# FFN1's first group: the second tile in three passes of high and low parts, plain row blocks first

**Profiler page.** The page is one execution under the profiler, slowest core; times in us unless marked ns, Lnnn a source line. Parts: engine busy times, 40 slices in busy tenths (PEclk is TensorE's granted clock), DMA queues, the critical chain, the costliest instruction groups (busy, mean ns, idle before and its releaser), DMA issues.

```text
span 733.4 us, 11249 instructions; the slowest of 8 cores (730.7 to 733.4 us)
## 1 busy us (share of the span) xinstructions
PE 723.5 (99%) x4342; PEld 659.0 (90%) x4342; DVE 608.8 (83%) x846; ACT 411.1 (56%) x573; POOL 40.4 (6%) x53
## 2 busy tenths in 40 slices
PE   8999999999999999999999999999999999999996
PEld 6789999999999999999999998999887776778884
DVE  4977889788878887888788989799669879799996
ACT  3544645563356325642564454551367886788885
POOL 0011011001100110011000000000000000000000
PEclk9999999999999999999999999999999999999999
DMA  8775876677667766875694774893229999999991
GB/s 250 213 144 114 203 164 136 160 181 148 146 155 192 144 141 152 201 146 117 168 222 106 225 192 148 236 316 116 75 55 318 325 337 318 331 318 322 334 323 64
DMA packets 48317, 145.84 MB, mean 199 GB/s; under 512 B 4616, under 2 KB 4744, under 8 KB 48008
## 3 DMA queue, kind: packets, MB, share of 16 engines
q1 hardware_dynamic: 38448, 111.95, 50.0%
q0 software_dynamic: 6480, 23.60, 18.2%
q10 hardware_dynamic: 3336, 9.59, 4.5%
HBM read 144.59 MB, written 3.15 MB: 201 GB/s over the span
## 4 chain that ended last, share of the span: by engine, by line
PE 93%; DVE 3%; ACT 1%; DMA 1%; issue 1%; SPq 0%; DVEq 0%; ACTq 0%
PE ps L785 27%; PE ps L787 27%; PE ps L786 27%; PE ps L1014 2%; PE ps L841 2%; PE ps L853 2%; DMA x<-x_in 1%; DVE w_lo L608 1%; PE ps L1270 1%; PE ps L1086 1%; ACT w_hi L1340 1%; PE ps L1154 1%; PE ps L1179 1%; PE ps L1216 0%; PE ps L1295 0%
## 5 line engine op out<-in xcount | busy, mean ns | idle before, releaser
L785 PE MATMUL ps<-s_hi,f_hi 128*128 128x320 f32 x560 | 174.0, 311 | 0.0
L787 PE MATMUL ps<-s_hi,f_lo 128*128 128x320 f32 x560 | 173.1, 309 | 0.0
L786 PE MATMUL ps<-s_lo,f_hi 128*128 128x320 f32 x560 | 173.0, 309 | 0.0
L1807 DVE TENSOR_TENSOR f_lo<-w_raw,f_hi 128x1024 fp32r<-128x1024 f32 x107 | 129.7, 1220 | 45.1 <-ACT f_hi L1349 44.9
L1349 ACT ACTIVATE f_hi<-w_raw 128x1024 fp32r<-128x1024 f32 x107 | 110.8, 1055 | 70.7 <-PE ps L787 40.3
L786 PEld LDWEIGHTS ps<-s_lo,f_hi 128*128 128x128 f32 x560 | 105.1, 188 | 0.1
L785 PEld LDWEIGHTS ps<-s_hi,f_hi 128*128 128x128 f32 x560 | 105.1, 188 | 0.1
L787 PEld LDWEIGHTS ps<-s_hi,f_lo 128*128 128x128 f32 x560 | 105.1, 188 | 0.0
L785 PE MATMUL ps<-d_hi,f_hi 128*128 128x320 f32 x312 | 96.5, 309 | 0.8 <-DVE x L1972 0.8
L608 DVE TENSOR_TENSOR w_lo<-w_raw,w_hi 128x1024 fp32r<-128x1024 f32 x75 | 90.6, 1222 | 8.1 <-ACT w_hi L1340 7.0
L787 PE MATMUL ps<-d_hi,f_lo 128*128 128x320 f32 x312 | 96.4, 309 | 0.0
(11 more groups left out here) (235 smaller groups left out, 1241.6 us busy)
## 6 DMA issues: line engine op xcount, KB each, us to landing
w_raw<-weights SPq DMA_DIRECT2D x152, 512.0 KB, 8.8
w_wide<-weights SPq DMA_DIRECT2D x54, 512.0 KB, 11.1
w_raw<-weights POOLq DMA_DIRECT2D x45, 512.0 KB, 8.7
x<-x_in SPq DMA_DIRECT2D x8, 320.0 KB, 8.8
bias_rows<-rel_ext ACTq DMA_DIRECT2D x4, 640.0 KB
bias<-bias_rows ACTq DMA_DIRECT2D x8, 320.0 KB, 7.6
gates<-b_gate ACTq DMA_DIRECT2D x1, 1536.0 KB, 9.1
w_raw<-weights SPq DMA_DIRECT2D x4, 256.0 KB, 8.2
```

The source lines that it names most:

```text
L785: nc.tensor.matmul(dst, sh, mh, start=start, stop=False, skip_group_check=chained)
L786: nc.tensor.matmul(dst, sh, ml, start=False, stop=False, skip_group_check=chained)
L787: return nc.tensor.matmul(dst, sl, mh, start=False, stop=stop, skip_group_check=chained)
L1807: nc.vector.tensor_tensor(f_lo[:, f_slot(p), :], whole_cut(p), f_hi[:, f_slot(p), :].bitcast(F32), ALU.subtract).then_inc(f_lo_done, 1)
```

**Starting point.**

| what | value |
|---|---|
| time, median of 3 runs | 737.79 us (736.59 to 738.21) |
| the profiled execution's own time | 735.24 us |
| span of its slowest core | 733.4 us |
| TensorE busy (PE) | 723.5 us, 99% |
| VectorE busy (DVE) | 608.8 us, 83% |
| ScalarE busy (ACT) | 411.1 us, 56% |
| granted TensorE clock, all cores | 0.998 to 0.999 |
| share of PE in the chain that ended last | 93% |

**Computes.**

```python
def rms_norm(x, g):
    xf = x.astype(jnp.float32)
    y = xf * lax.rsqrt(jnp.mean(xf * xf, axis=-1, keepdims=True) + EPS)
    return (y * g.astype(jnp.float32)).astype(x.dtype)

def swiglu_ffn(h, w_up, w_down):
    a, b = jnp.split(h @ w_up, 2, axis=-1)
    return (jax.nn.silu(a) * b) @ w_down

x = x + 0.5 * swiglu_ffn(rms_norm(x, ffn1_norm[l]), ffn1_w_up[l], ffn1_w_down[l])
```

**Change tried.** Unit 2 and unit 3 (the second tile's gate and value columns) get high and low parts, in slots 0 and 3 of the cuts, and up_direct takes three passes per product. The first half's products of both units come first. A row block "beside" is rounded and cut for it; the four plain row blocks are rounded and cut ahead of the row sums. VectorE's row sums move behind the first low parts. Units 2 and 3 give their place in w_raw free after their low part.

```diff
-ROW_PLAIN = {0: (0, 0), 2: (1, 0), 5: (1, 1)}
+BESIDE = ROWS
+ROW_PLAIN = {0: (0, 0), 2: (1, 0), 5: (1, 1), BESIDE: (0, 1)}
-DIRECT = ((0, 0), (0, 1), (1, 0), (1, 1), (2, 0), (2, 1), (3, 0), (3, 1))
+DIRECT = ((0, 0), (0, 1), (1, 0), (1, 1), (2, 0), (3, 0), (2, 1), (3, 1))
+PLAIN_DIRECT = 4
+DIRECT_ROWS = ((0, 2), (BESIDE, 5))
+DIRECT_SLOT = {2: 0, 3: 3}
-ROWS_AT = ((0, 0), (1, 0), (0, 1), (1, 1), (2, 0), (2, 1), (3, 0), (3, 1), (4, 0), (4, 1), (5, 0), (5, 1), (6, 0), (6, 1))
+ROWS_AT = tuple((m, chunk) for m in (0, 2, BESIDE, 5, 1, 3, 4, 6) for chunk in range(2))
+PLAIN_ROWS = 8
...
+        def row_parts(m):
+            return (b_hi, b_lo) if m == BESIDE else (s_hi[:, m], s_lo[:, m])
...
             def unit_used(f):
-                if f < 4:
+                if f in DIRECT_SLOT:
+                    sp.wait_ge(first_lo_done, f - 1)
+                elif f < 4:
...
             def up_direct(n):
                 s, half = DIRECT[n]
+                slot = DIRECT_SLOT[s]
+                pe.wait_ge(first_lo_done, s - 1)
                 if n == 6:
                     pe.wait_ge(rstd_done, 1)
-                if half == 0:
-                    f_raw_wait(pe, s)
                 for k in range(KT):
...
-                    mm = nc.tensor.matmul(bank(n)[:, 0:HN], w_raw[:, s, k * P:(k + 1) * P],
-                                          gained[:, k, half * HN:(half + 1) * HN], start=k == 0, stop=k == KT - 1)
+                    m = DIRECT_ROWS[half][k // (KT // 2)]
+                    if k % 2 == 0:
+                        row_lo_wait(pe, m, k % (KT // 2) // 2)
+                    hi, lo = row_parts(m)
+                    mm = step(bank(n)[:, 0:HN], both(f_hi, f_lo, ALL, slot, slice(k * P, (k + 1) * P)),
+                              both(hi, lo, ALL, k % (KT // 2)), k == 0, k == KT - 1)
...
ScalarE:
                     if p >= CUT:
                         act.wait_ge(f_used, cut_used(p - CUT))
+                    elif p >= 2:
+                        act.wait_ge(direct_done, DIRECT.index(({DIRECT_SLOT[u]: u for u in DIRECT_SLOT}[f_slot(p)], 1)) + 1)
...
+            def round_first(u):
+                f_raw_wait(act, u)
+                copy(f_hi[:, DIRECT_SLOT[u], :], f_raw(u), first_hi_done)
+
             first_squares(0)
-            round_rows_1(4)
+            round_rows_1(1)
             first_squares(1)
+            round_rows_1(1)
             first_squares(2)
             act.dma_start(params[:, KT:N_PAR], a["params"][:, KT:N_PAR]).then_inc(params_loaded, 16)
+            round_rows_1(1)
             first_squares(3)
+            round_rows_1(1)
+            round_first(2)
+            round_first(3)
             round_rows_1(4)
...
VectorE:
+            def first_low(u):
+                dve.wait_ge(first_hi_done, u - 1)
+                cut(f_lo[:, DIRECT_SLOT[u], :], f_raw(u), f_hi[:, DIRECT_SLOT[u], :], first_lo_done)
+
             dve.wait_ge(gain_loaded, 16)
-            gain_rows(0)
-            gain_rows(1)
-            sum_rows(1, range(1))
+            for k in range(4):
+                gain_rows(k)
             own_row_lo(1)
-            gain_rows(2)
-            own_row_lo(1)
-            gain_rows(3)
-            sum_rows(1, range(1, 2))
             gain_rows(4)
-            own_row_lo(1)
             add_first_squares(1)
             gain_rows(5)
             own_row_lo(1)
             gain_rows(6)
+            own_row_lo(1)
+            gain_rows(7)
             add_first_squares(2)
-            gain_rows(7)
-            sum_rows(3)
+            own_row_lo(1)
             add_first_squares(3)
             end_first_squares()
+            first_low(2)
+            first_low(3)
             own_row_lo(2)
-            sum_rows(4)
+            sum_rows(1)
             first_factors()
             own_row_lo(2)
-            sum_rows(6)
-            own_row_lo(2)
+            sum_rows(3)
             dve.wait_ge(rstd_done, 1)
             for n in range(4):
                 take_direct(n)
+            own_row_lo(2)
+            low_cuts(1)
+            take_direct(4)
             low_cuts(2)
+            take_direct(5)
             own_row_lo(2)
-            take_direct(4)
-            take_direct(5)
+            sum_rows(4)
+            sum_rows(6)
+            take_direct(6)
             low_cuts(CUT - 1)
-            take_direct(6)
             take_direct(7)
             own_row_lo(2)
             first_forms(0)
             first_difference(0)
+            own_row_lo(2)
```

More of the change, by code:

```diff
@@ L451, in program @@
         d_raw = into("d_raw", [P, UPS, 2, HN])
+        into = hid_region()
+        into("beside_rows", [P, 2, HN])
+        b_hi, b_lo = into("b_hi", [P, KT // 2, HN], F32R), into("b_lo", [P, KT // 2, HN], F32R)
         def hid_part(n):
@@ L533, in program @@
         f_hi_done, f_lo_done, f_used = sem("f_hi_done"), sem("f_lo_done"), sem("f_used")
+        first_hi_done, first_lo_done = sem("first_hi_done"), sem("first_lo_done")
         sum_landed = {j: sem(f"sum_landed{j}") for j in BY_DMA}
@@ L963, in _ @@
             up_first()
-            for n in range(4, len(DIRECT)):
+            for n in range(PLAIN_DIRECT, len(DIRECT)):
                 up_direct(n)
@@ L1422, in round_rows_1 @@
                         act.wait_ge(gained_done[ROW_PLAIN[m][0]], 2 * chunk + 2)
-                    copy(s_hi[:, m, 2 * chunk:2 * chunk + 2, :], whole_rows(m, chunk), s_hi_done)
+                    copy(row_parts(m)[0][:, 2 * chunk:2 * chunk + 2, :], whole_rows(m, chunk), s_hi_done)
                 rows_rounded[0] += count
+            def round_first(u):
+                f_raw_wait(act, u)
+                copy(f_hi[:, DIRECT_SLOT[u], :], f_raw(u), first_hi_done)
             first_squares(0)
-            round_rows_1(4)
+            round_rows_1(1)
             first_squares(1)
+            round_rows_1(1)
             first_squares(2)
             act.dma_start(params[:, KT:N_PAR], a["params"][:, KT:N_PAR]).then_inc(params_loaded, 16)
+            round_rows_1(1)
             first_squares(3)
+            round_rows_1(1)
+            round_first(2)
+            round_first(3)
             round_rows_1(4)
@@ L1470, in _ @@
             gate_silu(0, 0)
+            round_rows_1(2)
             round_cuts(CUT - 1)
+            gate_silu(0, 1)
             round_rows_1(2)
-            gate_silu(0, 1)
-            act.wait_ge(s_lo_done, len(ROWS_AT))
             for n, (kind, g, i) in enumerate(STEPS):
@@ L1482, in _ @@
                         gate_silu(g, i - (UPS - 2))
+                    if (g, i) == (1, 2):
+                        act.wait_ge(row_sum_done, 2 * len(ROW_SUMS))
+                        act.wait_ge(s_lo_done, PLAIN_ROWS)
                     if g % 2 == 1 and i in (2, 3):
@@ L1908, in own_row_lo @@
                     s = slice(2 * chunk, 2 * chunk + 2)
-                    cut(s_lo[:, m, s, :], whole_rows(m, chunk), s_hi[:, m, s, :], s_lo_done)
+                    hi, lo = row_parts(m)
+                    cut(lo[:, s, :], whole_rows(m, chunk), hi[:, s, :], s_lo_done)
             def gain_rows(k):
```

**Predicted.** TensorE was taken to bound this stretch: 3.4 us saved, but early waits leave 1.2 us, then VectorE's backlog starts the fourth product 1.6 us late. 737.8 + 1.6 gives near 739.3; predicted 739.2 us, range 736.4 to 741.2.

**Outcome.** The edit hardly moved the run time (+0.35%).

The changed kernel takes 739.43 us, median of 7 runs (738.91 to 740.32), against 737.79 us before. The ratio is 1.0035, 95% interval 1.0024 to 1.0045: it is slower by about 0.35%, or 2.6 us. The two medians lie only 1.6 us apart; the ratio rests on more executions of the kernel before than the three behind its median. The sign is clear either way: all seven times of the changed kernel lie above the highest of those three, 738.21 us.

What follows compares the result with a forecast made beforehand.

Steps and rivals of the forecast that it cites:

- Shorter passes: Second tile on TensorE: 32 plain fp32 products become 32 three-pass steps, 0.547 us to 0.44 us each, taking 3.4 us off.
- The first wait: Between first and second tile: the first low part of weights ends near 27.8 us, 1.8 us after TensorE is ready.
- The further 0.3 us: Near the start of the second tile: the wait for the factors costs TensorE about 0.3 us more.
- VectorE's backlog: Fourth product's low part ends near 57.2 us; TensorE, ready at 54.9, waits and starts that product 1.6 us later than before.
- The sum of VectorE's work: From 26.5 us to the end of the fourth product's low part: 28.9 us of VectorE work plus small waits.

**Why the time came out where it was forecast, and the mechanism did not.**

**Main cause.** The changed kernel is slower because TensorE stands idle for 1.5 to 3.5 us between the first tile and the second, waiting for VectorE's first low part of weights, and on most cores its granted clock then falls from 2.4 to 1.2 GHz for about 7 us. The profile of core 7, the slowest, where the wait is 2.4 us, gives the sum up to the first eviction, VectorE's first addition of results to x. Before, that came 70.5 us after the end of the first tile (26.02 to 96.56 us, core 6). Now it comes after a wait of 2.4 us and another 71.4 us. At full clock the 71.4 us would be 68.7, as cores 3 and 6 show. So the change itself saves 1.8 us, the wait takes 2.4 and the fall of the clock 2.7. The slowest of eight cores sets the time, and in each of the seven timed executions at least one core had a mean clock of 0.995 or less.

Core spans on another chip agree: a median of 735.4 us for cores of the changed kernel whose clock fell, 731.9 for those that kept it, and 732.8 for the kernel before. Of the 3.5 us between the first two not all is the clock, since the profiled cores that kept it had also waited less. Nor is 1 us the worth of the change at full clock in general: on the chip of the result the cores that kept their clock have a median of 733.2 us, and the eight of the profile before one of 731.7. By the sum above, the change at full clock gains only where the wait is shorter than 1.8 us.

Two runs show what the fall costs. Ten useless products in the idle stretch kept the clock of seven cores in the profiled execution at 1.00, and the core spans of that kernel have a median 0.8 us above those of the kernel before on the same chip, not 2.6. A wait of 2.0 to 3.0 us put into the kernel before, with plain products only, cost 3.0 us on cores that kept their clock and 6.6 us on those that did not. With the wait taken away, by two swapped steps (one rounding on ScalarE, one low part on VectorE), the core spans are 1.1 us below those of the kernel before.

The Trainium skill, page "TensorE: Matmul & The Clock Gate", section "What's actually happening", says that the array's clock has an idle state of 1.2 GHz and a busy one of 2.4 GHz, chosen by how busy TensorE has lately been. The traces agree: granted clock 0.50 in the rows behind the wait, steps 0.80 us apart in place of 0.44.

**Shorter passes: right in kind, too large.** The prediction said that 32 plain products of 0.547 us would become 32 steps of 0.44 us, 3.4 us less. At full clock the steps do start 0.44 us apart. But the 0.547 was read from the first tile, and the second was faster. With the small products in between, which take about 1 us twice in both kernels, it took 19.1 us before (26.02 to 45.08, core 6), so about 0.53 us a product, and takes 16.4 now (27.98 to about 44.4, core 6): 2.7 us less.

**The first wait: right in kind and size.** It was forecast as 1.8 us, from VectorE's wait for a rounding placed behind ScalarE's last squares. VectorE waited 2.04 us there on core 7, and TensorE 1.5 to 3.5 us, as a core ended its first tile at 24.3 to 26.5 us and had its first low part at 26.7 to 28.2. The further 0.3 us that the forecast held for the factors shows as a gap on no core. The step that failed is the one behind it: the wait was booked at its own length. That an idle stretch slows the work that follows was not considered, and no row of the trace before could show it, since TensorE had no such gap there and its clock was 1.00 in every stretch up to 100 us.

**VectorE's backlog: right in kind, far too large.** The prediction let TensorE wait 2.3 us for the low part of the fourth block product behind the second tile, and took its loss from there. On the cores with a full clock that wait is small: on core 6 the passes before the fourth product start every 0.15 us, and then one gap of 0.27 us stands ahead of it. A second gap, of 0.58 us, stands ahead of the fifth product (59.44). The single line behind the rows shows the same place on core 7.

```profile
54.66 0.31 PE L804 MATMUL ps<-s_lo,f_hi 128*128 128x320 f32 x1
54.81 0.31 PE L805 MATMUL ps<-s_hi,f_lo 128*128 128x320 f32 x1
55.08 0.41 PE L803 MATMUL ps<-s_hi,f_hi 128*128 128x320 f32 x1
55.33 0.31 PE L804 MATMUL ps<-s_lo,f_hi 128*128 128x320 f32 x1
...
59.44 0.38 PE L803 MATMUL ps<-s_hi,f_hi 128*128 128x320 f32 x1 [0.58 <-issue]
```

```profile
62.42 0.38 PE L803 MATMUL ps<-s_hi,f_hi 128*128 128x320 f32 x1 [0.40 <-issue]
```

The profile names no engine for that gap. On core 6 ScalarE's copy of a result out of the accumulators ends just before it, behind a rounding of weights:

```profile
58.93 0.41 ACT L1371 ACTIVATE up_gate<-ps 128x320 f32<-128x320 f32 x1
```

The same copy ends about 0.1 us before TensorE goes on on cores 3 and 7 too, so TensorE most likely waits for it; no run tests this. Together the two gaps cost 0.7 us on cores with a full clock, and core 7 has only the second. Neither is in the kernel before. The 2.7 us of shorter passes less these 0.7 are, to 0.2 us, the 1.8 us of the sum above.

The sum of VectorE's work was too long by 2.4 us. It took 30.7 us from the first low part to the end of the fourth product's, 28.9 of work and 1.8 of small waits; on core 6 it is 28.3 us, 26.71 to 55.03, with hardly any idle time. The count had even left something out: there are six low parts of weights in that stretch, not five, and 1.2 us for the factors' diagonal. But I had added up durations, and VectorE's instructions start before the one ahead has ended:

```profile
42.20 1.55 DVE L1802 TENSOR_TENSOR s_lo<-row_sums,s_hi 128x640 fp32r<-128x640 f32 x2
43.67 1.55 DVE L1862 TENSOR_TENSOR row_sums<-gained 128x640 f32<-128x640 f32 x2
...
46.61 0.48 DVE L1975 TENSOR_TENSOR up_gate<-ps,rstd 128x320 f32<-128x320 f32 x1
47.01 1.21 DVE L1846 TENSOR_TENSOR f_lo<-w_raw,f_hi 128x1024 fp32r<-128x1024 f32 x1
```

Pairs of 1.55 us start 1.47 us apart, and 0.48 us becomes 0.40: 0.08 us per instruction, over some forty of them, or about 3.4 us. On cores whose clock fell for about 7 us, TensorE is late enough that the fourth product's low part is there before it is wanted. Moving 1.55 us of VectorE's work behind that point took 0.4 us off the way to the first eviction and 0.5 us off the core spans, with and without a fall.

**The time.** 739.2 us was forecast and 739.43 measured, but that is luck, as misses cancel. The forecast held 2.3 us for waits that were really 0.7 us, 3.4 us of saving that was really 2.7, and nothing for the clock, which took 2.7 us on a core where it was down for about 7 us. It also held nothing for 1.0 us that the slowest profiled core lost near 727 us, where TensorE waited for a hidden product of the second feed-forward block and weights landed late; the profile before has no such wait, the profiles of the variants have it on at most three cores and for 0.6 us at most, and its cause stays open.

**What to carry to other kernels.**

Price an idle stretch of TensorE ahead of dense work as the stretch plus what half the clock may cost behind it (here 1.1 to 3.9 us), and look at the granted clock by stretch and by core, because busy time stays at 100% there. When an operand is to be split for the first product behind a phase, put its low part ahead of every sum that nobody waits for yet: here two swapped steps, one on ScalarE and one on VectorE, made of a slower kernel one whose core spans are 1.1 us below those of the kernel before. Work of a busy VectorE is added up from the starts in its timeline, not from durations.

**What the runs showed of the hardware that was not expected.**

In the profiled executions the clock fell after waits of 1.8 to 3.6 us and stayed after waits of up to 2.4 us (once it fell after 1.3 us, behind ten useless products); in that overlap, cores of one execution with waits of 2.27 and 2.36 us went different ways. A fall lasted about 7 us on core 7 (29.8 to 36.6 us) with TensorE fully busy in it; one core of a later execution of the same kernel was down for about 10 us (clock 0.59 from 26 to 28 us, 0.50 to 36, 0.85 to 38), and others, with a mean of 0.79 from 28 to 36 us, for about 3. Cores of one execution ended up to 6 us apart (731.5 to 737.6 us), and the time, set by the slowest of eight, showed the bad case in all seven timed executions.
